# Two attentions in one phase, with loads of a stage issued in the stage before it

## The diff under test

C and D run in one block. The projection's SyncE program issues C's loads of Q and K, then of V and gates: in the first layer of all parts but the last, in the second layer of all. C's tiles lie at fixed addresses for that. In the shared block SyncE issues C's remaining loads, D's loads, C's stores, the loads of the linear attention, and D's stores, in this order. TensorE waits for C's last item before D. GpSimd prepares the linear attention's small weights there; the low-rank rows are cast on VectorE alone, in eight pieces in the middle of D.

```diff
+C_AT = 145856
...
             self.proj(l)
-            self.attn_c(l)
-            self.attn_d(l)
+            self.attention(l)
             self.gla(l)
...
+        C = self.c_tiles(l)
...
+            for j in range(len(C['cuts']) - 1 if l == DEPTH - 1 else len(C['cuts']) - 2):
+                gl = C['group'][j]
+                if l == DEPTH - 1:
+                    q.wait_ge(mm, len(chunk))
+                    q.wait_ge(mmlr, n)
+                q.wait_ge(st1[gl % 2], before(gl + 2, T_stores))
+                self.load_qk(q, C, j)
+            q.wait_ge(mm, len(chunk))
+            q.wait_ge(mmlr, n)
+            for j in range(len(C['cuts']) - 1 if l == DEPTH - 1 else len(C['cuts']) - 2):
+                gl = C['group'][j]
+                q.wait_ge(st0[gl % 2], before(gl + 2, tok_stores))
+                self.load_vg(q, C, j)
...
+    def c_tiles(self, l):
+
+        S = self.S
+        need_ctx = l < DEPTH - 1
+        NK, NQ = (NTILE, NTILE) if need_ctx else (HALO, OWN)
+        c, lo = Carve(self.nc, "_c%d" % l, C_AT if need_ctx else WB_AT), Carve(self.nc, "_cl%d" % l, C_AT - 4096 if need_ctx else C_AT)
+        C = dict(l=l, NK=NK, NQ=NQ, q_first=0 if need_ctx else 2)
+        C['QT'], C['KT'] = c("cQT", [128, 2, NK * 128], BF16), c("cKT", [128, NK * 128], BF16)
+        C['msk'] = c("cmsk", [128, 2, 256], BF16)
+        C['V1'], C['G'] = c("cV1", [128, NK, 132], BF16), c("cG", [128, NQ, 256], BF16)
+        rest = c if need_ctx else lo
+        C['Y'], C['PT'] = rest("cYs", [128, NQ, 256], BF16), rest.ring("cPT", [128, 1024], BF16, 6)
+        C['es'], C['den'] = lo("ces", [128, 4], F32), lo.ring("cden", [128, 8], F32, 3)
+        C['cuts'] = [0, 6, 14, 22, NK] if need_ctx else [0, 6, NK]
+        ends = [t0 + n4 for t0, n4 in GROUPS[l]]
+        C['group'] = [ends.index(b) for b in C['cuts'][1:]]
+        parts = len(C['group'])
+        C['qk_in'], C['vg_in'] = [S('c_qk_in%d' % j) for j in range(parts)], [S('c_vg_in%d' % j) for j in range(parts)]
+        self.C = C
+        return C
+
+    def load_qk(self, q, C, j):
+        a, b = C['cuts'][j], C['cuts'][j + 1]
+        t = slice(a * 128, b * 128)
+        q.e.dma_start(out=C['QT'][:, :, t], in_=self.CT[0:2, :, t].rearrange("j p t -> p j t")).then_inc(*C['qk_in'][j].up(16))
+        q.e.dma_start(out=C['KT'][:, t], in_=self.CT[2, :, t]).then_inc(*C['qk_in'][j].up(16))
+
+    def load_vg(self, q, C, j):
+        a, b = C['cuts'][j], C['cuts'][j + 1]
+        q.e.dma_start(out=C['V1'][:, a:b, :], in_=tm(self.CV1, a, b)).then_inc(*C['vg_in'][j].up(16))
+        a, b = max(a, C['q_first']), min(b, C['NQ'])
+        q.e.dma_start(out=C['G'][:, a:b, :], in_=tm(self.Gs[:, 512:768], a, b)).then_inc(*C['vg_in'][j].up(16))
...
     def attn_c(self, l):
-        S, L = self.S, self.L[l]
-        need_ctx = l < DEPTH - 1
-        NK, NQ = (NTILE, NTILE) if need_ctx else (HALO, OWN)
-        q_first = 0 if need_ctx else 2
-        c = Carve(self.nc, "_c%d" % l, self.top)
-        QT, KT = c("cQT", [128, 2, NK * 128], BF16), c("cKT", [128, NK * 128], BF16)
-        V1, Gg, Ys = c("cV1", [128, NK, 132], BF16), c("cG", [128, NQ, 256], BF16), c("cYs", [128, NQ, 256], BF16)
-        msk, es = c("cmsk", [128, 2, 256], BF16), c("ces", [128, 4], F32)
-        PT = c.ring("cPT", [128, 1024], BF16, 6)
-        den = c.ring("cden", [128, 8], F32, 3)
+        S, L, C = self.S, self.L[l], self.C
+        NK, NQ, q_first = C['NK'], C['NQ'], C['q_first']
...
-        cuts = [0, 6, 14, 24, NK] if need_ctx else [0, 6, NK]
+        cuts, qk_in, vg_in = C['cuts'], C['qk_in'], C['vg_in']
...
+        early = len(cuts) - 1 if l == DEPTH - 1 else len(cuts) - 2
...
+        def arrived(q, sigs, j):
+
+            q.wait_ge_base(sigs[j]) if j < early else q.wait_ge(sigs[j], 32)
...
         def sp(q):
             q.e.dma_start(out=msk, in_=self.cmask_d).then_inc(*m_in.up(16))
             q.e.dma_start(out=es, in_=L['sinkb']).then_inc(*m_in.up(16))
-            for j in range(parts):
-                a, b = cuts[j], cuts[j + 1]
-                t = slice(a * 128, b * 128)
-                q.e.dma_start(out=QT[:, :, t], in_=self.CT[0:2, :, t].rearrange("j p t -> p j t")).then_inc(*qk_in[j].up(16))
-                q.e.dma_start(out=KT[:, t], in_=self.CT[2, :, t]).then_inc(*qk_in[j].up(16))
-                q.e.dma_start(out=V1[:, a:b, :], in_=tm(self.CV1, a, b)).then_inc(*vg_in[j].up(16))
-                a, b = max(a, q_first), min(b, NQ)
-                q.e.dma_start(out=Gg[:, a:b, :], in_=tm(self.Gs[:, 512:768], a, b)).then_inc(*vg_in[j].up(16))
+            for j in range(early, len(cuts) - 1):
+                self.load_qk(q, C, j)
+                self.load_vg(q, C, j)
+
+        def sp_out(q):
...
-                        q.wait_ge(qk_in[j], 32)
+                        arrived(q, qk_in, j)
...
+        def done(q):
+            q.wait_ge(yd, n)
+        return dict(sp=sp, sp_out=sp_out, pe=pe, act=act, dve=dve, done=done)
+
+
+    def attn_d(self, l, beside):
...
-        c = Carve(self.nc, "_d%d" % l, self.top)
+        c = Carve(self.nc, "_d%d" % l, self.top, C_AT - 4096 if need_ctx else C_AT)
...
+                if n // 2 <= i < n // 2 + 8:
+                    self.gla_input(q, beside, i - n // 2)
+
+        return dict(sp=sp, sp_out=sp_out, pe=pe, act=act, dve=dve)
+
+
+    def attention(self, l):
+        c, a = self.attn_c(l), self.gla_tiles(l)
+        d = self.attn_d(l, a)
+
+        def sp(q):
+            c['sp'](q)
+            d['sp'](q)
+            c['sp_out'](q)
+            self.gla_loads(q, a)
+            d['sp_out'](q)
+
+        def pe(q):
+            c['pe'](q)
+            c['done'](q)
+            d['pe'](q)
+
+        def act(q):
+            c['act'](q)
+            d['act'](q)
+
+        def dve(q):
+            c['dve'](q)
+            d['dve'](q)
+
+        def pool(q):
+            self.gla_weights(q, a)
+
+        self.run(sp=sp, pe=pe, act=act, dve=dve, pool=pool)
...
+    def gla_tiles(self, l):
+
+        S = self.S
+        need_ctx = l < DEPTH - 1
+        nq = NTILE if need_ctx else OWN - 2
+        c = Carve(self.nc, "_ah%d" % l, C_AT)
...
+    def gla_loads(self, q, hi):
+        L, l = self.L[hi['l']], hi['l']
+        for r in range(3):
+            q.e.dma_start(out=hi['LRf'][r * 32:(r + 1) * 32, :], in_=self.LrT).then_inc(*hi['lr_in'].up(16))
+            q.e.dma_start(out=hi['Wf'][r * 32:(r + 1) * 32, :], in_=L['wdec'][0:32, :]).then_inc(*hi['wd_in'].up(16))
+        for r in range(2):
+            q.e.dma_start(out=hi['Wf'][96 + r:97 + r, :], in_=L['wdec'][32:33, :]).then_inc(*hi['wd_in'].up(16))
+        q.e.dma_start(out=hi['tri'], in_=self.tri_d[:, 0:2, :]).then_inc(*hi['k_in'].up(16))
+        q.e.dma_start(out=hi['blk'], in_=self.blk_d).then_inc(*hi['k_in'].up(16))
+        for i, (a, b) in enumerate(by4(0, NTILE)):
+            a0 = 0 if l < DEPTH - 1 or b <= HALO else 128
+            q.e.dma_start(out=hi['A'][:, a:b, a0:512], in_=tm(self.Aqkv[:, a0:512], a, b)).then_inc(*hi['a_in'][i].up(16))
+
+    def gla_weights(self, q, hi):
...
+        q.wait_ge(hi['wd_in'], 80)
+        q.e.memset(hi['ones'], 1.0).then_inc(*lxp.up())
+        q.wait_ge(lxp, 1)
+        q.e.memset(LRx[96:98, :], 1.0).then_inc(*lxp.up())
...
+    def gla_input(self, q, hi, j):
+        w = slice(j * (NT // 8), (j + 1) * (NT // 8))
+        q.wait_ge(hi['lr_in'], 48)
+        q.e.tensor_copy(out=hi['LRx'][0:96, w], in_=hi['LRf'][:, w]).then_inc(*hi['low'].up())
+        q.wait_ge(hi['low'], 2 * j + 1)
+        q.e.tensor_tensor(out=hi['LRx'][32:64, w], in0=hi['LRf'][32:64, w], in1=hi['LRx'][32:64, w],
+                          op=ALU.subtract).then_inc(*hi['low'].up())
 
     def gla(self, l):
         S, L = self.S, self.L[l]
         need_ctx = l < DEPTH - 1
-        c = Carve(self.nc, "_a%d" % l, self.top)
+        c = Carve(self.nc, "_a%d" % l, self.top, C_AT)
+        hi = self.hi
...
-            q.wait_ge(lr_in, 48)
-            q.e.activation(out=LRx[0:32, :], in_=LRf[0:32, :], func=AF.Copy)
-            q.e.activation(out=LRx[64:96, :], in_=LRf[64:96, :], func=AF.Copy).then_inc(*lx.up())
...
-            q.wait_ge(lx, 1)
-            q.wait_ge(low, 2)
-            q.wait_ge(lxp, 7)
...
-                    q.wait_ge(a_in[x // 4], 16)
+                    q.wait_ge_base(a_in[x // 4])
...
-            q.wait_ge(lr_in, 48)
-            q.e.tensor_copy(out=LRx[32:64, :], in_=LRf[32:64, :]).then_inc(*low.up())
-            q.wait_ge(low, 1)
-            q.e.tensor_tensor(out=LRx[32:64, :], in0=LRf[32:64, :], in1=LRx[32:64, :], op=ALU.subtract).then_inc(*low.up())
-            q.wait_ge(lxp, 7)
+            q.wait_ge_base(hi['k_in'])
```

More of the change, by code:

```diff
@@ L655, in attn_c @@
     def attn_c(self, l):
-        S, L = self.S, self.L[l]
-        need_ctx = l < DEPTH - 1
-        NK, NQ = (NTILE, NTILE) if need_ctx else (HALO, OWN)
-        q_first = 0 if need_ctx else 2
-        c = Carve(self.nc, "_c%d" % l, self.top)
```

(63 more changed lines are left out.)

## The program it belongs to

```python
def hybrid_layer(x, ctx, ...):                       # 2 layers; x (4, 4096, 1024), ctx (4, 256, 1024)
    pl, pc = split_proj(h_l @ w_in), split_proj(h_c @ w_in)        # modulated RMS-normed tokens
    a_l, a_c = gla_mixer(...)                        # A: linear attention, both directions, decays from a_lr
    b_l = fourier_mix(pl['b_v'], fnet_w)             # B
    c_l, c_c = swa_mixer(...)                        # C: banded attention, window 128, sink logit
    d_l, d_c = na_mixer(...)                         # D: neighbourhood attention with a bias
    y = concat([a * silu(a_g), b * silu(b_g), c * silu(c_g), d * silu(d_g)]) @ w_out
    x = x + gate_l[:, None, :] * y
```

## Baseline

| what | value |
|---|---|
| time, median of 3 | 2070.46 us (2063.34 to 2128.09) |
| the profiled execution: time, span of its slowest core | 2058.54 us, 2057.0 us |
| spans of the 8 cores | 2019.2 to 2057.0 us |
| busy share of TensorE, VectorE, ScalarE, GpSimd | 77%, 57%, 59%, 21% |
| mean granted TensorE clock of the core profiled | 0.832 |
| ScalarE, exponentials of the bias at the start of D, first layer | 4.78 us |
| first layer: first load issued of C, of D, of `gla` | at 584.9, 675.0 and 811.4 us |

### Its profile

One profiled execution on the slowest core, in us unless ns is written; L12 is line 12 of the kernel. 1 busy time (PEld: TensorE's weight loads), 2 busy tenths in 40 slices (PEclk: granted clock), 3 DMA queues, 4 the chain that ended last, 5 costly groups with the idle time before them and its releaser, 6 DMA issues. The chain is left out here.

```text
span 2057.0 us, 43339 instructions; the slowest of 8 cores (2019.2 to 2057.0 us)
## 1 busy us (share of the span) xinstructions
PE 1590.2 (77%) x13398; PEld 901.4 (44%) x13398; DVE 1171.8 (57%) x3500; ACT 1215.8 (59%) x2522; POOL 432.8 (21%) x565
## 2 busy tenths in 40 slices
PE   7199999999649496799375997699996668383768
PEld 1044444444324264562165443355544435261644
DVE  0136766666635375788673565367775136487635
ACT  0166777666459596974570221677778779684511
POOL 0013444434510000203010111134454100200001
PEclk9599999999869698559657999799997888655579
DMA  9723444443250802506296997333333333500477
GB/s 273 151 77 98 107 107 107 97 98 89 67 162 28 242 23 61 171 13 195 59 231 164 286 322 252 108 98 108 112 109 115 101 119 112 144 2 22 109 200 281
DMA packets 149831, 268.74 MB, mean 131 GB/s; under 512 B 26116, under 2 KB 96888, under 8 KB 147368
## 3 DMA queue, kind: packets, MB, share of 16 engines
q1 hardware_dynamic: 121176, 166.31, 27.6%
q0 software_dynamic: 28432, 99.67, 18.0%
HBM read 197.48 MB, written 84.31 MB: 137 GB/s over the span
## 5 line engine op out<-in xcount | busy, mean ns | idle before, releaser
L468 PE MATMUL psb<-Wb,hT_p 128*128 128x512 bf16 (+2 forms) x2752 | 603.7, 379 | 19.0 <-ACT sA_p L417 18.6
L468 PEld LDWEIGHTS psb<-Wb,hT_p 128*128 128x128 bf16 x2752 | 272.8, 99 | 326.9 <-issue 42.1
L402 ACT ACTIVATE hT_p<-psb,modT,Amod 128x128 bf16<-128x128 f32 x544 | 193.8, 446 | 0.0
L1515 PE MATMUL psb<-Wo_o,yT_o 128*128 128x512 bf16 x800 | 184.7, 385 | 4.8 <-DMA Wo_o<-wo 4.8
L881 ACT ACTIVATE dPT_d<-psb 128x1024 bf16<-128x1024 f32 (+1 forms) x196 | 158.6, 898 | 9.4 <-PE psb L848 8.7
L1487 ACT ACTIVATE yT_o<-psb 128x1024 bf16<-128x1024 bf16 x50 | 51.2, 1024 | 165.3 <-PE psb L1502 165.3
L454 PE MATMUL psb<-ident_f_sb,xn_p 128*128 128x128 f32 x544 | 80.5, 292 | 85.5 <-ACT xn_p L394 59.7
L577 POOL TENSOR_TENSOR cqk_p<-nrm_p,wc_p 128x384 f32<-128x384 f32 x54 | 60.6, 1122 | 320.7 <-DVE nrm_p L530 313.2
L1543 DVE TENSOR_TENSOR tg_o<-psb,GB_o 128x512 f32<-128x512 f32 x100 | 69.2, 692 | 95.1 <-PE psb L1515 95.1
L1515 PEld LDWEIGHTS psb<-Wo_o,yT_o 128*128 128x128 bf16 x800 | 77.2, 99 | 91.6 <-issue 10.8
L752 ACT ACTIVATE cPT_c<-psb 128x512 bf16<-128x512 f32 (+1 forms) x143 | 112.7, 957 | 6.7 <-PE psb L723 6.6
(11 more groups left out here) (183 smaller groups left out, 3338.6 us busy)
## 6 DMA issues: line engine op xcount, KB each, us to landing
xt_p<-xin SPq DMA_DIRECT2D x34, 512.0 KB, 3.6
oxt_o<-xin SPq DMA_DIRECT2D x34, 512.0 KB, 8.3
X<-xo_o POOLq DMA_DIRECT2D x34, 512.0 KB, 8.2
xt_p<-X SPq DMA_DIRECT2D x34, 512.0 KB, 3.8
yt_o<-Ymix SPq DMA_DIRECT2D x50, 256.0 KB, 8.5
Wb<-wp POOLq DMA_DIRECT2D x16, 776.0 KB, 27.8
adaw_m<-ada_w SPq DMA_DIRECT2D x8, 1536.0 KB, 12.6
Gs<-sG_p POOLq DMA_DIRECT2D x12, 1024.0 KB, 6.3
```

What stands on the lines that cost most here:

```text
L402: a = q.e.activation(out=hT[i % 3][:, kc, :], in_=TP[half][:, kk * 128:(kk + 1) * 128], func=AF.Identity, scale=Am[:, kc, mi:mi + 1], bias ...
L468: m = q.e.matmul(MM[g % 4][:, 0:c1 - c0], lhsT=hT[i % 3][:, kc, :], rhs=Wb[:, kc, c0:c1], start=(kc == 0), stop=(kc == 7))
L1515: m = q.e.matmul(MM[g % 6], lhsT=yT[i % 3][:, k, :], rhs=Wo[:, k, h * 512:(h + 1) * 512], start=(k == 0), stop=(k == 7))
```

## A guess before measuring

The prediction took ScalarE to set the pace inside the attentions, with savings only at the stage doors, where engines wait for first transfers. 17 + 33 + 39 - 9 = 80 us gave about 1987 us, range 1958 to 2016 us.

## Measured

Faster: a run takes 2.5% less time than it did.

The changed kernel took 2010.52 us (median of 4, 2003.48 to 2018.39) against 2066.9 us for the kernel before: ratio 0.9752, 95% interval 0.9714 to 0.979, so 51 us less. Some executions, that of 2128.09 us of the kernel before among them, ran with the cores of one die at a lower granted clock; the ratios and the times of the experiments leave those out. The profiled execution took 2014.39 us, with a span of 2012.9 us on its slowest core, core 0. Its mean granted clock was 0.841, that of all cores 0.841 to 0.847.

The account below looks back on a forecast made before the run.

Parts of the forecast that it names:

- the forecast of 33 us: Between the attentions: K and V loads run behind the first attention, bias exponentials stay on ScalarE; about 33 us saved.
- nothing there gets shorter: Inside the attentions: ScalarE sets the pace, busy 59.70 of 60 us in the second, so no time goes there.
- the forecast of 39 us: Into the linear attention: 48 us of low-rank wait and casts go, some 4 us a layer remain; about 39 us saved.
- the forecast of 17 us saved: Into the first attention: TensorE's K waits of 15.8 and 11.7 us shrink to some 5 us a layer.
- 3 us in all for early loads beside the last stores: At the projection's end: loads issued early beside its last stores cost 3 us in all.
- the forecast of 9 us: Given back: 3 us a layer for VectorE's casts and subtraction in the second attention, 3 us in all for early loads.
- The way to no gain that the forecast named: Later stages: granted clock falls below 0.832, projection and output matmuls stretch 3 to 4%, giving back 45 us; about 2035 us.

## Review

### Why the prediction was right in its direction and wrong in two of its terms

Forecast were 1987 us, a gain of 80 us, with a range of 1958 to 2016 us. Measured were 2010.52 us, a gain of 51 us by the ratio of 0.9752 and of 53 us by the stages. The main cause of the gain is that the first loads of D and of the linear attention no longer stand between stages. The door of a stage, from the last exponential of the stage before to its own first one, took 22.3 and 22.2 us before D and now takes 5.6 and 5.2 us, and 25.5 and 27.2 us before the linear attention and now 6.1 and 6.9 us. That is 73.4 us off the path in two layers. With the linear attention's loads and casts alone put back into its own block, its door went back to 25.9 and 27.5 us. Nothing undid D's loads alone: for that door the two profiles are the evidence.

Between the attentions, the forecast of 33 us, from TensorE's waits for K and V less the bias's exponentials: right, 33.7 us. Of the 5.6 us that remain in the first layer 4.8 us are those exponentials on ScalarE. The wait for V, 4.8 us, lay behind D's first exponential and so not in this door. With nothing of the linear attention beside it, D in the shared block took 108.4 us in the first layer, against 112.1 us in the kernel before, so part of that wait was saved inside D, and the forecast's "nothing there gets shorter" missed by 3.7 us. How much of it is the wait for V is not separated: TensorE of the kernel before also stood 1.5 to 4.8 us on each core there, for the reason told below.

Into the linear attention, the forecast of 39 us: right, 39.7 us. The forecast added ScalarE's wait for the low-rank rows, 32.7 us in two layers, and the four casts of 3.83 us behind it, and left 4 us a layer (48 - 8 is 40, not 39). To add the two was sound: with only the casts put back, the door was 14.0 and 14.8 us; so the loads gave 11.9 and 12.7 us of it and the casts 7.9 us in each layer, two times 3.83 us and a little.

Into the first attention, C, the forecast of 17 us saved: wrong, 5 us were lost. The failed step is that "with these loads begun in the projection, the barrier and the small mask and sink load remain, some 5 us a layer". It took TensorE's wait of 15.8 and 11.7 us for the wait on the loads. A wait is counted from the engine's own last instruction, and TensorE had finished long before the projection did. Core 0 of the kernel before, first layer:

```profile
570.39 0.63 PE L485 MATMUL psb<-ident_b_sb,dqk_p 128*128 128x128 bf16 x4
...
580.26 0.33 SPq L687 DMA_DIRECT2D cmsk_c<-cmask  x1
580.64 0.43 SPq L688 DMA_DIRECT2D ces_c<-sinkb  x1
...
585.42 0.58 PEld L723 LDWEIGHTS psb<-cQT_c,cKT_c 64*128 64x128 bf16 x8 [14.67 <-issue]
```

TensorE ended at 571.0 us, the projection's last stores landed at 577.4 us, the first load of C was issued at 580.26 us, and TensorE went on at 585.4 us. Only 5.2 us lay behind the issue. In the changed kernel, with K long there, TensorE still went on 3.0 us after the issue of the mask (582.96 to 585.99 us), released by the sink logits; that saved 2.2 us in the first layer. In the second layer the early loads hold SyncE, and with it the block's end, 5.4 us longer (12.9 against 7.5 us from the last projection matmul to the mask's issue), and put the mask and sink logits behind them, which took 1.8 us more; the forecast's 3 us in all for early loads beside the last stores were too few. With C's loads put back into the attention block alone, the second layer's stretch from the last projection matmul to C's first exponential fell from 21.1 to 14.3 us.

What the work beside D takes back, the forecast of 9 us, which was 3 us a layer for VectorE's casts and subtraction and 3 us in all for the early loads: the mechanism of VectorE was right, the size too small, and the loads beside D were put at nothing, the second step that failed. D became 15.3 us longer than before, and 18.5 us longer than with nothing of the linear attention beside it (117.2 against 108.4 us, 62.5 against 52.8 us). With the casts alone taken out of D it was 111.2 and 55.7 us, so the eight pieces, in which VectorE casts and subtracts the low-rank rows in the midst of D, cost 12.8 us, not 6, and the loads and small weights beside D 5.7 us. A piece occupies VectorE for 1.15 us and makes an item (one token tile with one pair of heads) of 1.62 us last 2.42 us. The forecast weighed it against VectorE's idle time, 44.5 of 60 us busy. What counts is that D's chain from ScalarE's exponential over VectorE's multiplication back to TensorE's next scores has little play: with the pieces spread over every fourth item of the first layer, each still cost 0.6 us, against 0.75 us in a row; over every second item of the second layer it was 0.45 us, against 0.85 us.

The loads' part showed as TensorE standing 1.3 to 3.5 us in the second layer's D, once on each of the eight cores, with no wait for another engine or a load. On the slowest core 344 GB/s came in around it, with a granted clock of 0.66 in that stretch (a mix of 1.2 and 2.4 GHz). With nothing of the linear attention beside D, no core had such a stop.

The trace shows that TensorE stood for its own instructions. One DMA queue, in packets of 16,384 bytes that the profile calls instruction, carries 114 of them for TensorE's 29,356 instructions, so it is taken to be TensorE's. In the changed kernel's D TensorE has 19 such stops of 0.7 us or more on the eight cores, and it went on 1.25 to 1.51 us after a packet had ended in every one. In the second layer that packet came 415 to 473 instructions after the one before, where about 256 are usual; with nothing beside D the distance never passed 355 there. GpSimd's work is not the cause: the kernel before has such stops in the first layer's D, with its own loads still running and GpSimd idle. The Trainium skill's page "Runtime: NRT & Kernel Launch", section "Instruction fetch mechanics", says that an engine's instructions are fetched in blocks over a DMA queue of its own while it runs; this trace agrees, with the 114 packets on one queue. Why the packet is late beside loads is not shown. In the 3 us before it the other queues moved 157 to 259 GB/s. With only the large loads taken away it was 136 to 183 GB/s, and the stops were shorter, 0.8 to 2.7 us, not gone.

The way to no gain that the forecast named, a lower clock of all later stages with 2035 us, did not come: the mean granted clock was 0.841 to 0.847 against 0.832 to 0.842 before.

By terms, the forecast was 17 + 33 + 39 - 9 = 80 us, and the stages show -5.0 + 33.7 + 39.7 - 15.3 = 53.1 us. The 3 us for early loads, in the forecast's 9, are inside the measured -5.0.

### What to carry to other kernels

A wait on a load at the start of a stage is worth only the time from the load's issue, or from the end of the stage before, whichever is later; read both from the trace before pricing the door. Loads issued early on the queue that also closes the stage can hold the stage back, and the next stage waited for what it needs first, here 2 KB of logits issued behind them; whether issuing them ahead would save it, no run here tried. Side work put on an engine in the midst of a tight chain costs the bottleneck engine the delay of the chain at each piece, not the share of idle time that it fills; spreading the pieces saved 1.2 of their 6.0 us in one layer and 3.2 of 6.8 us in the other.

### What the runs showed of the hardware

TensorE stopped for 1.3 to 3.5 us within a run of matmuls that wait for nothing, on every core, in a stretch with loads beside it (344 GB/s on the slowest core), and went on 1.25 to 1.51 us after a late packet of 16,384 bytes of its instructions had ended; without the loads there was no such stop. The issue of a load of C on SyncE's queue took 0.4 us with the queue free and 3.5 to 11.9 us behind a row of large ones. Beside GpSimd's casts and subtractions, VectorE's bf16 multiplication of two SBUF operands went from 424 ns to up to 985 ns: moving the casts to GpSimd bought back 3.1 us of 6 to 7 us a layer.
